# 512 instead of 384 prompt tokens on the gathered path of a PEER layer, and gather steps spread evenly over each turn

### What does this kernel compute?

```python
def peer_ffn(h, w_pq, sub_keys, peer_u, peer_v):
    ...
    def block(tb):
        q = (tb @ w_pq).reshape(PEER_BLOCK, PEER_HEADS, 2, PEER_HALF)
        s = jnp.einsum('thcd,ckd->thck', q, sub_keys).astype(jnp.float32)
        s_top, i_top = lax.top_k(s, PEER_TOPK)
        ...
        best_s, pos = lax.top_k(cand_s, PEER_TOPK)
        idx = jnp.take_along_axis(cand_i, pos, axis=-1)
        gate = jax.nn.softmax(best_s, axis=-1).astype(tb.dtype)
        act = jax.nn.gelu(jnp.einsum('thkd,td->thk', peer_u[idx], tb), approximate=False)
        return jnp.einsum('thk,thkd->td', gate * act, peer_v[idx])
```

### Which lines change?

GT goes from 3 to 4: 512 tokens are gathered (16 picks a turn), 576 are dense, in two chunks of 288 columns. The places of gather steps in a turn are now computed by a function, `steps`, which gives each of the 32 places one step. The query product takes its columns in pieces of 512, 288 and 288, and the normalisations cut their operations where gathered and dense tokens meet.

```diff
--- before.py
+++ after.py
@@ -40,10 +40,11 @@
 CHUNKS = [(0, 384), (384, 384), (768, 320)]
 EPS = 1e-6
 PHEADS, NKEYS, TOPK = 8, 128, 16
-GT = 3
+GT = 4
 GTOK = GT * P
 DTOK = T - GTOK
-DCHUNKS = [(0, 352), (352, 352)]
+DCHUNKS = [(0, 288), (288, 288)]
+SPLIT = [(0, 512), (512, 288), (800, 288)]
 PICKS = PHEADS * TOPK
 SLOTS = 4
 
@@ -218,8 +219,11 @@
                 for k in range(KT):
                     to = val[:, k, :] if split else dst[:, k, :]
                     for c, (a, n) in enumerate(cols):
-                        op = nc.vector.scalar_tensor_tensor(to[:, a:a + n], src[:, k, a:a + n], gain[:, k:k + 1],
-                                                            bank[1 + c][:, 0:n], ALU.mult, ALU.mult)
+                        for x, m in spans:
+                            lo, hi = max(a, x), min(a + n, x + m)
+                            if lo < hi:
+                                op = nc.vector.scalar_tensor_tensor(to[:, lo:hi], src[:, k, lo:hi], gain[:, k:k + 1],
+                                                                    bank[1 + c][:, lo - a:hi - a], ALU.mult, ALU.mult)
                     op.then_inc(val_ready.sem, 1)
                 if split:
                     low(nc.vector, v, 0)
@@ -1377,7 +1381,7 @@
 
 
 
-    cols = CHUNKS if tokens == T else [(0, tokens)]
+    cols = SPLIT if isinstance(rhs[0], Joined) else CHUNKS if tokens == T else [(0, tokens)]
     wide = to.shape[-1]
     turns = outs // 2
     with Phase(nc) as ctx:
@@ -2122,6 +2126,7 @@
     R = GT * PICKS
     PER = R // TURNS
     OPS = 2 * PER
+    PLACES = 2 * M + O
     ORDER = [("v", 0, 0), ("v", 1, 0), ("u", 3, 0), ("v", 2, 0), ("u", 0, 1), ("v", 3, 0), ("u", 1, 1), ("u", 2, 1)]
     FIRST = 3
     HB, OB = (0, 1, 2), (3, 4, 5)
@@ -2158,9 +2163,9 @@
         dotted, dot_gelu, coef_ready, axpy = signal("dotted"), signal("dot_gelu_ready"), signal("coef_ready"), signal("accumulated")
         acc_taken, acc_turned = signal("acc_taken"), signal("acc_turned")
 
-        def low_rank(j):
-
-            return 0 if j == 4 else j
+        def steps(turn, p):
+
+            return range(OPS * turn + p * OPS // PLACES, OPS * turn + (p + 1) * OPS // PLACES)
 
         with nc.Block() as block:
             @block.sync
@@ -2206,29 +2211,26 @@
                     gather(n)
                 for j in range(FIRST):
                     low("u", j, 0)
+                def gathers(turn, p):
+                    for e in steps(turn, p):
+                        if e % 2 == 0:
+                            gather(e // 2 + 2)
                 for turn in range(TURNS):
                     last = turn == TURNS - 1
-                    n = PER * turn + 2
                     low("v", 0, turn)
-                    gather(n)
-                    low("v", 1, turn)
-                    gather(n + 1)
-                    low("u", 3, turn)
-                    low("v", 2, turn)
-                    gather(n + 2)
-                    if not last:
-                        low("u", 0, turn + 1)
-                    gather(n + 3)
-                    low("v", 3, turn)
-                    gather(n + 4)
-                    gather(n + 5)
-                    for m in range(3):
-                        gather(n + 6 + m)
-                    if not last:
-                        low("u", 1, turn + 1)
-                        low("u", 2, turn + 1)
-                    for m in range(3):
-                        gather(n + 9 + m)
+                    for s in range(M):
+                        if s in (0, 2, 4):
+                            low("v", s // 2 + 1, turn)
+                        if s == 1:
+                            low("u", 3, turn)
+                        if s == 3 and not last:
+                            low("u", 0, turn + 1)
+                        gathers(turn, 2 * s)
+                        gathers(turn, 2 * s + 1)
+                    for o in range(O):
+                        if o in (1, 7) and not last:
+                            low("u", 1 + o // 7, turn + 1)
+                        gathers(turn, 2 * M + o)
 
             @block.tensor
             def _(pe):
@@ -2358,15 +2360,15 @@
                         if not ahead:
                             hidden_high(q)
                         for p in (2 * s, 2 * s + 1):
-                            if p % 4 != 3:
-                                gather_step(OPS * turn + 3 * (p // 4) + p % 4)
+                            for e in steps(turn, p):
+                                gather_step(e)
                     for o in range(O):
                         if o == 1 and not last:
                             high("u", 1, turn + 1)
                         if o == 7 and not last:
                             high("u", 2, turn + 1)
-                        if o % 4 != 3:
-                            gather_step(OPS * turn + PER + 3 * (o // 4) + o % 4)
+                        for e in steps(turn, 2 * M + o):
+                            gather_step(e)
                 take_acc(GT - 1)
 
             @block.vector
@@ -2430,18 +2432,18 @@
                         ahead = s >= M - CH
                         if not (ahead and last):
                             gate(q)
-                        if 2 * s % 4 != 3:
-                            gather_step(OPS * turn + 3 * (2 * s // 4) + 2 * s % 4)
+                        for e in steps(turn, 2 * s):
+                            gather_step(e)
                         if not ahead:
                             low(q)
-                        if (2 * s + 1) % 4 != 3:
-                            gather_step(OPS * turn + 3 * ((2 * s + 1) // 4) + (2 * s + 1) % 4)
+                        for e in steps(turn, 2 * s + 1):
+                            gather_step(e)
                     if turn == 0:
                         v.wait_ge(h_loaded.sem, h_loaded.at(KT))
                     for o in range(O):
                         add(turn, o)
-                        if o % 4 != 3:
-                            gather_step(OPS * turn + PER + 3 * (o // 4) + o % 4)
+                        for e in steps(turn, 2 * M + o):
+                            gather_step(e)
                 accumulate(R - 1)
                 v.wait_ge(last_loaded.sem, last_loaded.at(KT))
                 for k in range(KT):
```

### Where does the old version spend its time?

One profiled execution on the slowest core, in us unless ns is written; L12 is line 12 of the kernel. 1 busy time (PEld: TensorE's weight loads), 2 busy tenths in 40 slices (PEclk: granted clock), 3 DMA queues, 4 the chain that ended last, 5 costly groups with the idle time before them and its releaser, 6 DMA issues. The chain is left out here.

```text
span 5831.3 us, 75795 instructions
## 1 busy us (share of the span) xinstructions
PE 4751.7 (81%) x28237; PEld 4262.8 (73%) x28237; DVE 3401.7 (58%) x7702; ACT 1560.5 (27%) x2965; POOL 1548.3 (27%) x823
## 2 busy tenths in 40 slices
PE   5999999987887666867943445599999999999996
PEld 3777777775555665846943444599999999999996
DVE  2444444443555212212169999577777787787776
ACT  2222222222322102111002333233333332333332
POOL 0111111111000212012100000255555555555562
PEclk8999999988998887988967888899999999999998
DMA  1000000001110311321210422788888888888885
GB/s 64 27 26 26 26 26 26 27 6 44 45 38 34 129 71 60 123 81 68 85 39 15 114 82 67 224 288 282 289 283 285 286 297 284 285 294 285 282 297 195
DMA packets 299966, 802.49 MB, mean 138 GB/s; under 512 B 43584, under 2 KB 188992, under 8 KB 245696
## 3 DMA queue, kind: packets, MB, share of 16 engines
q0 software_dynamic: 55296, 402.68, 19.5%
q1 hardware_dynamic: 207552, 350.36, 17.5%
q10 hardware_dynamic: 36864, 46.15, 2.5%
HBM read 709.22 MB, written 89.89 MB: 137 GB/s over the span
## 5 line engine op out<-in xcount | busy, mean ns | idle before, releaser
L2203 POOL DMA_INDIRECT residual<-in_peer_rows,pick_index x384 | 514.9, 1341 | 1364.5 <-POOLq L66 817.3
L126 PE MATMUL psum_banks<-f_dense_hi,exp_u_hi 128*128 128x352 f32 x2048 | 670.0, 327 | 82.6 <-POOL exp_u_lo L2194 62.5
L2400 DVE CUSTOM_DVE_ANT_0 residual<-residual,f_rows 128x1024 f32<-128x1024 f32 x384 | 669.0, 1742 | 49.0 <-DMA residual<-in_peer_rows,pick_index 48.8
L126 PE MATMUL psum_banks<-exp_hidden_hi,exp_v_hi 128*128 128x352 f32 x2048 | 661.8, 323 | 10.1 <-issue 8.2
L127 PE MATMUL psum_banks<-f_dense_lo,exp_u_hi 128*128 128x352 f32 x2048 | 665.9, 325 | 0.0
L128 PE MATMUL psum_banks<-f_dense_hi,exp_u_lo 128*128 128x352 f32 x2048 | 665.7, 325 | 0.0
L127 PE MATMUL psum_banks<-exp_hidden_lo,exp_v_hi 128*128 128x352 f32 x2048 | 660.3, 322 | 0.0
L128 PE MATMUL psum_banks<-exp_hidden_hi,exp_v_lo 128*128 128x352 f32 x2048 | 660.2, 322 | 0.0
L476 PE MATMUL psum_banks<-x_normed,dn_weights 128*128 128x384 f32 (+1 forms) x1536 | 528.3, 488 | 12.8 <-DMA dn_conv_w<-in_dn_conv_w 12.8
L2412 DVE SCALAR_TENSOR_TENSOR psum_banks<-residual,exp_coefs,psum_banks 128x1024 f32<-128x1024 f32 x381 | 487.3, 1279 | 0.0
L126 PEld LDWEIGHTS psum_banks<-f_dense_hi,exp_u_hi 128*128 128x128 f32 x2048 | 391.0, 191 | 92.8 <-issue 43.0
(11 more groups left out here) (472 smaller groups left out, 9433.4 us busy)
## 6 DMA issues: line engine op xcount, KB each, us to landing
exp_stage<-in_peer_u SPq DMA_DIRECT2D x128, 512.0 KB, 4.9
exp_stage<-in_peer_v SPq DMA_DIRECT2D x128, 512.0 KB, 4.0
exp_gates<-expert_gates ACTq DMA_DIRECT2D x256, 176.0 KB, 4.4
expert_gates<-route_gates SPq DMA_DIRECT2D x5, 8192.0 KB, 31.4
dn_weights<-in_w_dn SPq DMA_DIRECT2D x8, 2048.0 KB, 7.3
retrieval_q<-w_pq_stage SPq DMA_DIRECT2D x16, 576.0 KB, 2.8
residual<-retrieval_q SPq DMA_DIRECT2D x9, 1024.0 KB, 6.0
heads<-mixed_heads SPq DMA_DIRECT2D x16, 544.0 KB, 9.4
```

Source lines behind the costliest of these rows:

```text
L126: nc.tensor.matmul(out, w[0], x[0], start=start, stop=False)
L2203: nc.gpsimd.indirect_dma_start(slot[:, n % SLOTS, :, :].rearrange("p x n -> p (x n)"), None, d["peer_rows"], bass.IndirectOffsetOnAxis(ap= ...
L2400: nc.vector.tensor_tensor_reduce(u, u, xg[:, g, :], 1.0, 0.0, ALU.mult, ALU.add, dots[:, r:r + 1]).then_inc(dotted.sem, 1)
```

### What were the times without the change?

| what | value |
|---|---|
| time, median of 3 runs | 5826.39 us |
| the profiled execution | 5833.06 us, its span 5831.3 us |
| TensorE, VectorE, ScalarE, GpSimd busy | 81%, 58%, 27%, 27% of the span |
| 4000 to 4400 us: TensorE busy | 390.31 us, 2,419 matmuls |
| 5200 to 5600 us: TensorE busy | 390.08 us, 2,418 matmuls |
| 5200 to 5600 us: VectorE, GpSimd busy | 311.29 us, 222.25 us |
| 5200 to 5600 us: granted clock, DMA share, rate | 0.99, 0.82, 285 GB/s |
| one-hots of the routing, first and last start | 3163.3 us, 3698.5 us |
| first and last accumulation of a picked row | 3764.2 us, 5781.3 us |

### Faster or slower?

The edit cost 4.8% of the run time.

The changed kernel takes 6105.83 us (median of 4 runs, 6097.7 to 6115.28) against 5824.66 us of the kernel before: the ratio is 1.0485, with a 95% interval of 1.0465 to 1.0504. It is 281 us slower.

A forecast was written before the change was run, and what follows sets the result against it. The prediction took DMA's floor of about 64 us a turn, with gaps and four slots 66.5 us, to bound the expert stage. It summed 5826 + 93 - 77 + 5 to about 5845 us and forecast 5840 us, range 5750 to 5925.

The forecast's parts named there:

- TensorE would need only some 52 us a turn with 288 columns: Expert stage: TensorE, which set the pace before, alone needs about 52 us a turn; that gain can't be had in full.
- DMA needs about 64 us a turn for 16 gathers and the weights, a floor: Expert stage: 16 gathers take 47 us, with weights and gates about 64 us a turn against 53 before.
- VectorE needs 58 to 60 us and its waits: Expert stage: 49.5 us a turn plus 10 to 12 for four more picks, less 2 for narrower operations; ScalarE waits extra.
- The turn would be 66.5 us, 2.9 us more than before, and 93 us in all: Expert stage: DMA has gaps and gathers only four slots, so 66.5 us a turn, 93 us more over 32 turns.
- The wait before the dot product should grow from almost nothing: Expert stage: the wait before the dot product should grow from almost nothing; no size given.
- The strongest rival: Expert stage: gapless transfers and even gather steps keep a turn at 64 us, routing gain stays, 5762 us; chance of faster 0.38.
- The routing would get 77 us shorter: Routing stage: VectorE sets the pace and makes no one-hots for 128 tokens, at 333 + 272 ns each: 77 us saved.
- Some 5 us for the rest: One more tile of token rows, the larger last load and the split normalisations cost some 5 us.
- The four terms: Whole kernel: 5826 us before, 93 more in the expert stage, 77 less in routing, 5 for the rest: about 5845 us.

### Why was the prediction wrong?

The main cause of the outcome: with 16 gathers a turn, the four slots that they go round in set the pace of the expert stage. A slot is free again only 18.6 us after it was last free (2.1 us until GpSimd issues the gather, 8.6 us until the dot product, 7.8 us until the accumulation ends), so a pick takes 4.64 us and 16 of them 74.2 us, where a turn took 63.5 us before. In the stage VectorE waited 69 us of 400 for gathers to land, 13 us before. With a fifth slot, and the same gathers and operations in the stage, the kernel took 5935.0 us instead of 6105.8 us, 171 of the 281 us lost. And the kernel before, given three slots instead of four, took 6117.9 us, where it took 5819.1 us with four in the same comparison. The ring is not the whole of it: with five slots a turn still takes 68.7 us.

Forecast were 5840 us, with 5750 to 5925 as the range; measured 6105.8 us. Point by point:

- TensorE would need only some 52 us a turn with 288 columns: right. In the changed kernel undisturbed matmuls start 0.13 us apart at the full clock, 384 of them in 51 us.
- DMA needs about 64 us a turn for 16 gathers and the weights, a floor: its terms held. A turn of 74.2 us at a DMA share of 0.84 to 0.85 holds 62 to 63 us of transfers. It was not what bound: with the fifth slot the share rose to 0.89 and the turn shrank to 68.7 us.
- VectorE needs 58 to 60 us and its waits: about right as a load. 77% of 74.2 us is 57 us.
- The turn would be 66.5 us, 2.9 us more than before, and 93 us in all: this step failed. It took the larger of the two loads and put a small surcharge on it for gaps and for "only four slots". The slots are not a surcharge but a limit with a length of its own, and the trace of before showed its parts: 1.6 us until the issue, which stands behind weight subtractions, a landing of 7.7 us, and 9.3 us from the dot product to the end of an accumulation that follows only after the next pick's dot product. Before the change a pick had 5.3 us, and a gather was there 2.6 us early. At the 4.2 us a pick that 66.5 us a turn ask for, four slots allow a cycle of 16.6 us, and the cycle of before without its slack was 18.6 us (21.2 less 2.6), so 66.5 us were out of reach unless some part became shorter. That 18.6 us over four slots give 74 us a turn, which is what came, is partly luck: the parts moved. In the changed kernel the issue took 2.1 us and the last part 7.8 us, which with the landing of 7.7 us is 17.6 us, and 0.9 us of slack was still in the measured 18.6 us. The stage grew by 330 us, not by 93.
- How much of the rest belongs to the surcharge stays open. Of the 10.7 us that a turn got longer, the fifth slot takes back 5.5 us (74.2 to 68.7), and 5.2 us stay where 2.9 us were forecast. But VectorE still waits 29.1 us in 400 for gathers there, 5.0 us a turn, where it was 2.0 us a turn before the change.
- With the ring eased, loads come next. With gathers of half the size (only the rows of u) a turn took 66.9 us (5875.5 us in all), with VectorE busy 87% of the time; with four slots and the accumulation moved straight behind its dot product 69.6 us (5968.1 us). So with the ring eased in three ways the turn was 67 to 70 us, somewhat above the forecast and well above the 63.5 us of before. In none of them were the waits for gathers gone (35.5, 16.0 and, with five slots, 29.1 us in 400), so what the loads alone would take is not shown. None of these runs is faster than the kernel before.
- "The wait before the dot product should grow from almost nothing": it did, from 13 to 69 us in 400, and more than the sum allowed for: the prediction named the right sign and gave it too small a price.
- The strongest rival had the even spacing of the gather steps hide what is left, so that a turn stays at 64 us and the kernel takes 5762 us. It did not: put alone into the kernel of 384 gathered tokens, the spacing cost 35 us (5860.2 against 5824.8 us). The order on GpSimd matters once the ring is tight: in its program five gathers of a turn stand straight behind a weight subtraction, the first of them behind two. With these gathers put ahead of the subtractions, the changed kernel took 6007.7 us, 98 us less.
- The routing would get 77 us shorter: right in kind, too large. The stage behind it starts 58.9 us earlier. The term was 128 tokens at 333 + 272 ns, and these records overlap. The windows view of the one-hots in the kernel before (704 tokens), then in the changed one (576 tokens); columns: stretch, its length, busy time and records of TensorE, its weight loads and VectorE, granted clock, DMA share, GB/s:

```profile
2700.00:3800.00 1100.00, 212.50 (x1408) 180.63 (x1408) 318.86 (x1408) 0.81 0.30 92
```

```profile
2700.00:3800.00 1100.00, 173.90 (x1152) 147.77 (x1152) 260.93 (x1152) 0.80 0.32 101
```

318.86 us of VectorE for 704 tokens is 0.453 us a token, 58 us for 128, and the two rows differ by 57.9 us: that is what was saved.

- Some 5 us for the rest: what follows the stage grew by 4.3 us. The four terms (5826 + 93 - 77 + 5) give 5847 us, not the 5840 us of the forecast; this changes nothing in the argument.

What stays open: with five slots the kernel is still 116 us above the one before in the same comparison (5935.0 against 5819.1 us), though its stage starts earlier. The runs do not part VectorE's load, its waits for gathers that are left (29.1 us in 400, 12.7 us before the change), its waits for ScalarE (50.5 us, 60.0 us before), the DMA share of 0.89 and the order of the steps.

### What carries over to other kernels?

A ring of buffers is a bound beside the engines and the DMA: the shortest time from free to free, landing and the consumer's lag included, divided by the number of buffers. Work it out before adding users to the ring; the slack of today (how early a load lands before it is wanted) tells about how much the rate may rise while the order of the work stays, here 2.6 us over four slots, from 5.3 to some 4.6 us a pick. The order can shorten the cycle too: with the same four slots, gathers put ahead of the subtractions gave 4.43 us a pick, and accumulations at once 4.35 us. When three engines are each near 80% after a change and each waits for the next, look for what is passed round between them, and test it by adding or removing one buffer.

### What did the runs show of the hardware?

- A dot product on VectorE (both inputs in the core's memory) takes 1.23 us alone and, in the timeline of the changed kernel, 3.23 us when GpSimd has begun a subtraction before it. There GpSimd's subtraction runs from 4550.48 to 4552.86 and the dot product from 4550.73 to 4553.96: it ends 1.1 us after the subtraction, as if it had only begun then. The Trainium skill, "SBUF — State Buffer", section "SBUF: two separate sides", calls the port pair that the two engines share an "exclusive lock, not a bandwidth split", held for a whole instruction, also between a VectorE instruction with two inputs in SBUF and a GpSimd instruction that reads SBUF; the trace agrees. In the mean a dot product took 1.68 us in the changed kernel, so as an estimate this is some 7 us of a turn (16 x 0.45).
- TensorE's granted clock fell from 0.99 to 0.90 over the stage once it had to wait. The windows of the changed kernel around one such wait:

```profile
4540.00:4545.00 5.00, 2.73 (x21) 2.50 (x19) 3.34 (x5) 0.80 (x3) 0.67 (x1) 1.00 1.02 423
4545.00:4550.00 5.00, 2.69 (x11) 2.69 (x12) 4.60 (x8) 1.54 (x5) 1.20 (x2) 0.70 0.89 295
4550.00:4555.00 5.00, 4.33 (x31) 4.10 (x30) 5.00 (x6) 0.90 (x3) 4.14 (x2) 0.96 0.59 221
```

After it had stood idle from 4542.7 to 4547.3 its matmuls started 0.24 us apart until 4550.4, and then 0.13 us apart again: the lower level, 1.2 GHz, and then 2.4 GHz. The clock was not the limit, as TensorE stood idle at least 84 us in 400, waiting for VectorE in the main, but it takes part of what the narrower chunks had freed.

- DMA went up to 423 GB/s for 5 us in that first window, with 299 GB/s in the mean of the stage. The Trainium skill, "DMA: Bandwidth & Descriptors", section "Bandwidth", gives 436 GB/s as the ceiling of the 16 engines; the trace agrees in that no window of 5 us read here went above it. The same section has a lower limit, about 358 GB/s, bind between HBM and SBUF. The 5 us at 423 GB/s, nearly all of it gathers from HBM, lie above that, and the measurement decides; the means over the stage, 285 GB/s before the change and 323 GB/s with five slots, lie below.
